# Output projection in rounded passes, pool projections one tile ahead, and the router's order of work

## The diff under test

The output projection takes three passes for each product: both operands are split into a rounded high part and a rest, and high times high, high times rest and rest times high are summed. ScalarE rounds, VectorE subtracts. The high parts of `wout` lie in `ring_low[0]` and `ring_low[4]`, so the loads of GATE_0 and GATE_1 of the first expert move behind the last mixed tile, ahead of DOWN_1. The pool projection of tile 0 is issued ahead of the first scores, and each later one a tile earlier than before. The attention halves of tiles 0 and 3 are projected ahead of the others. The router's transposes of a tile lie between the two column halves of the next tile's projection, and the order of VectorE's router work follows. The ranks and the count of rounds are computed ahead of the gates.

```diff
--- before.py
+++ after.py
@@ -126,6 +126,9 @@
         o += NT * P
         v_prev = ring[5][:, o:o + NT * P].rearrange("p (m n) -> p m n", m=NT)
         wout = [h[:].rearrange("p (k n) -> p k n", k=KC) for h in wout_rows]
+        wout_high_rows, wout_low_rows = (ring_low[0], ring_low[4]), (high_of[1], high_of[2])
+        wout_parts = [[x[:].rearrange("p (k n) -> p k n", k=KC) for x in (wout_high_rows[h], wout_low_rows[h])]
+                      for h in range(2)]
 
         work_0 = lent("work_0", [P, KC * SEQ])
         wp_high = lent("wp_high", [P, KC * SEQ], F32R)
@@ -135,6 +138,7 @@
         x_splits = [sb("x_split0", [P, 2 * KC * CAP], F32R)]
         sb("work_1_end", [P, KC * SEQ - 4 * KC * CAP])
         work_2 = lent("work_2", [P, KC * SEQ])
+        mix_high_rows = lent("mix_high", [P, KC * SEQ], F32R)
         x_splits.append(sb("x_split1", [P, 2 * KC * CAP], F32R))
         y_both = sb("y_both", [CAP, 2 * D])
         gate_parts = sb("gate_parts", [P, NT, 3 * NEP], BF16)
...
@@ -154,7 +157,9 @@
         probsT_rows.append(third[2][:, 3 * D:4 * D])
         probsT_prev = [r[0:PREV, 0:512].rearrange("p (h q) -> p h q", h=4) for r in probsT_rows]
         probsT_own = [r[:, 512:1024].rearrange("p (h q) -> p h q", h=4) for r in probsT_rows]
-        fT = third[2].rearrange("p (k n) -> p k n", k=KC)
+        fT = third[2].rearrange("p (t k n) -> p t k n", t=NT, k=KC)
+        mix_high = mix_high_rows[:].rearrange("p (t k n) -> p t k n", t=NT, k=KC)
+        mix_low = ring_low[3][:].rearrange("p (t k n) -> p t k n", t=NT, k=KC)
 
         parts_of = [(high_of[1], ring[0], high_of[2]),
                     (ring_low[2], ring[3], ring_low[3]),
...
@@ -358,8 +364,6 @@
             sp.dma_start(g_ffn, a["norm_ffn_g"][0].partition_broadcast(P)).then_inc(g_ffn_in, 16)
             for h in range(2):
                 sp.dma_start(wout[h], w_out[:, :, h * COLS:(h + 1) * COLS]).then_inc(wout_in[h], 16)
-            for u in (GATE_0, GATE_1):
-                load(0, u)
             sp.wait_ge(pooled, NG)
             for u in (UP_0, UP_1, DOWN_0):
                 load(0, u)
@@ -372,7 +376,8 @@
                 sp.dma_start(bias_rows[1:NE + 1, 2:4, q, :], down).then_inc(bias_stored, 16)
                 sp.dma_start(bias_rows[1:NE + 1, 4:6, q, :], up).then_inc(bias_stored, 16)
             sp.wait_ge(mixed, NT)
-            load(0, DOWN_1)
+            for u in (GATE_0, GATE_1, DOWN_1):
+                load(0, u)
             sp.wait_ge(bias_stored, 16 * 12)
 
             bias_at = sp.alloc_register("bias_start")
@@ -571,9 +576,28 @@
                                          bias=col(VB_P + g, 1))
                     i.then_inc(proj_set, 1)
 
+            def p_out(g):
+                act.wait_ge(proj, 7 + g)
+                s.activation(pT[:, g, META:], bank[4][:], ACT.Identity, bias=col(VB_P + g, 1)).then_inc(p_set, 1)
+
+            def mix_high_out(m):
+                act.wait_ge(attended, m + 1)
+                s.activation(mix_high[:, m, 0:4, :], bank[7][:].rearrange("p (c q) -> p c q", c=4), ACT.Copy
+                             ).then_inc(mix_high_set, 1)
+
+            def wout_high(h):
+                act.wait_ge(wout_in[h], 16)
+                for p in range(2):
+                    s.activation(half_unit(wout_high_rows[h], p), half_unit(wout_rows[h], p), ACT.Copy
+                                 ).then_inc(wout_high_set, 1)
+
+            p_out(0)
             for m in range(NT):
-
                 for g in range(2):
+                    if g and m:
+                        if m == 1:
+                            act.wait_ge(parts_set, 1)
+                        mix_high_out(m - 1)
                     act.wait_ge(max_set, 2 * m + g + 1)
                     for h in range(HALF * g, HALF * g + HALF):
                         s.activation(probs[:, h, :], bank[h // 2][:, (h % 2) * KEYS:(h % 2 + 1) * KEYS], ACT.Exp,
@@ -581,16 +605,21 @@
                     heads = slice(HALF * g, HALF * g + HALF)
                     s.activation(sink_e[:, heads], sink_e[:, heads], ACT.Exp).then_inc(exp_set, 1)
 
-                act.wait_ge(proj, 7 + m)
-                s.activation(pT[:, m, META:], bank[4][:], ACT.Identity, bias=col(VB_P + m, 1)).then_inc(p_set, 1)
+                if m < NT - 1:
+                    p_out(m + 1)
 
                 for g in range(2):
                     act.wait_ge(probs_T, 2 * m + g + 1)
                     s.activation(probsT_own[g], bank[6 if g == 0 else 1][:].rearrange("p (h q) -> p h q", h=4),
                                  ACT.Copy).then_inc(probsT_set[g], 1)
+                if m == NT - 2:
+                    wout_high(0)
+            mix_high_out(NT - 1)
+            wout_high(1)
             for g in range(NG):
                 act.wait_ge(pooled, g + 1)
-                s.activation(mixT[:, 4 + g, :], bank[2 + g][:], ACT.Copy, scale=col(V_SCALE + g, 1)).then_inc(pooled_set, 1)
+                s.activation(mix_high[:, :, 4 + g, :], bank[2 + g][:].rearrange("p (t q) -> p t q", t=NT), ACT.Copy,
+                             scale=col(V_SCALE + g, 1)).then_inc(pooled_high_set, 1)
 
             def high_part(u, S, landed, buffer, used=None):
 
@@ -775,9 +804,20 @@
                                        in1=pT[:, g, META:L], op0=ALU.mult, op1=ALU.subtract).then_inc(diff_set, 1)
 
             def mix_out_of(m):
-                dve.wait_ge(attended, m + 1)
-                v.tensor_copy(mixT[:, 0:4, m * P:(m + 1) * P], bank[7][:].rearrange("p (c q) -> p c q", c=4)
-                              ).then_inc(mix_set, 1)
+                dve.wait_ge(mix_high_set, m + 1)
+                v.tensor_tensor(mix_low[:, m, 0:4, :], bank[7][:].rearrange("p (c q) -> p c q", c=4),
+                                mix_high[:, m, 0:4, :], ALU.subtract).then_inc(mix_set, 1)
+
+            def wout_low(h, p):
+                dve.wait_ge(wout_high_set, 2 * h + p + 1)
+                v.tensor_tensor(half_unit(wout_low_rows[h], p), half_unit(wout_rows[h], p),
+                                half_unit(wout_high_rows[h], p), ALU.subtract).then_inc(wout_low_set, 1)
+
+            def pooled_low(g):
+                dve.wait_ge(pooled_high_set, g + 1)
+                v.scalar_tensor_tensor(out=mix_low[:, :, 4 + g, :], in0=bank[2 + g][:].rearrange("p (t q) -> p t q", t=NT),
+                                       scalar=col(V_SCALE + g, 1), in1=mix_high[:, :, 4 + g, :], op0=ALU.mult,
+                                       op1=ALU.subtract).then_inc(pooled_set, 1)
 
             for m in range(NT):
 
@@ -794,9 +834,6 @@
                                                 op0=ALU.mult, op1=ALU.max))
                     v.tensor_tensor(sink_e[:, heads], sinks[:, heads], mx[:, heads], ALU.subtract)
                     v.tensor_scalar(negm[:, heads], mx[:, heads], -1.0, None, ALU.mult).then_inc(max_set, 1)
-                if m:
-                    mix_out_of(m - 1)
-
                 for g in range(2):
                     heads = slice(HALF * g, HALF * g + HALF)
                     dve.wait_ge(exp_set, 2 * m + g + 1)
@@ -804,6 +841,10 @@
                     then(v.reciprocal(den[:, heads], den[:, heads]))
                     v.tensor_tensor(probs[:, heads, :], probs[:, heads, :], spread(den[:, heads], KEYS), ALU.mult
                                     ).then_inc(probs_set, 1)
+                    if m and g == 0:
+                        mix_out_of(m - 1)
+                    if m == NT - 1:
+                        wout_low(0, g)
                 for g in range(2):
                     dve.wait_ge(probs_T, 2 * m + g + 1)
                     v.tensor_copy(probsT_prev[g], bank[5 if g == 0 else 0][0:PREV, :].rearrange("p (h q) -> p h q", h=4)
@@ -813,7 +854,11 @@
 
             mix_out_of(NT - 1)
             pool_windows(NG - 2)
+            wout_low(1, 0)
+            wout_low(1, 1)
             pool_windows(NG - 1)
+            for g in range(NG):
+                pooled_low(g)
 
             def low_part(u, S, buffer, pieces=(0, 1)):
 
...
@@ -852,17 +897,12 @@
             dve.wait_ge(g_ffn_in, 16)
             for t in range(NT):
                 residual(t)
+                if t:
+                    top4(t - 1)
                 if t < NT - 1:
                     h_row(t)
-                if t == 1:
-                    dve.wait_ge(parts_set, 1)
-                if t:
-                    f_out(t - 1)
-                    if t < NT - 1:
-                        top4(t - 1)
-            f_out(NT - 1)
+                f_out(t)
             h_row(NT - 1)
-            top4(NT - 2)
             top4(NT - 1)
             v.tensor_tensor(top_e[:], top[:, :, 0:TOPK], top[:, :, 0:1].to_broadcast([P, NT, TOPK]),
                             ALU.subtract).then_inc(top_set, 1)
@@ -879,6 +919,15 @@
             v.tensor_copy(mask_b[:], mask[:]).then_inc(mask_set, 1)
             dve.wait_ge(mask_set, 1)
             then(v.tensor_scalar(mask[:], mask[:], FAR, CAP - FAR, ALU.mult, ALU.add))
+
```

(72 more changed lines are left out.)

## What the kernel has to compute

```python
u = rms_norm(h, norm_mix_g[l])
proj = jnp.matmul(u, w_in[l]) + b_in[l]
...
a = window_attention(q, k, v, attn_sinks[l])
pm = multiscale_pool(p_in, w_pool[l], pool_scale[l])
mix = jnp.concatenate([a, pm], axis=-1)
h = h + jnp.matmul(mix, w_out[l])
f = rms_norm(h, norm_ffn_g[l]).reshape(B * L, D_MODEL)
...
logits = jnp.matmul(h, w_router).astype(jnp.float32) + b_router.astype(jnp.float32)
top_logit, top_idx = lax.top_k(logits, TOP_K)
gates = jax.nn.softmax(top_logit, axis=-1)
...
gate = jnp.minimum(xb @ w_gate[e] + b_gate[e], SWIGLU_LIMIT)
up = jnp.clip(xb @ w_up[e] + b_up[e], -SWIGLU_LIMIT, SWIGLU_LIMIT)
glu = gate * jax.nn.sigmoid(SWIGLU_ALPHA * gate)
return ((up + 1.0) * glu) @ w_down[e] + b_down[e]
```

## Where the time went without the edit

| quantity | value |
|---|---|
| time, median of 3 runs (lowest to highest) | 1407.84 us (1404.11 to 1408.5) |
| profiled execution, its own time | 1407.88 us |
| its span | 1406.0 us |
| PE busy | 1352.9 us (96%) |
| DVE, ACT busy | 1136.1 us, 897.7 us |
| loads of wout: requested after, landed (by the PE waits they end) | 129.2 us; 141.1 and 146.4 us |
| scores of tile 3 done | 121.6 us |
| attention of tile 3 done | 134.2 us |
| output projection, first product to last | 141.1 to 204.5 us |
| PE busy from 220 to 240 us | 5.3 us of 20 |
| PE busy from 300 to 1350 us (expert loop) | 1050.0 us of 1050 |
| chain of waits, share of the span: PE | 94% |

### Its profile

How to read it: one execution, slowest core, us unless ns; L and a number is a source line. 1 busy time by engine, 2 the same in 40 slices (tenths; PEclk the granted TensorE clock), 3 DMA queues, 4 the chain that set the end, 5 groups by cost and what they waited for, 6 DMA issues and landing times.

```text
span 1406.0 us, 18821 instructions
## 1 busy us (share of the span) xinstructions
PE 1352.9 (96%) x6513; PEld 881.1 (63%) x6513; DVE 1136.1 (81%) x1112; ACT 897.7 (64%) x816; POOL 229.6 (16%) x160
## 2 busy tenths in 40 slices
PE   7998995999999999999999999999999999999995
PEld 5787454666666666666666666666666666666663
DVE  6246137788889888888888888888888888888885
ACT  5133104577777777777777777777777777777774
POOL 2100001111111111111111111111111111111110
PEclk9999995999999999999999999999999999999998
DMA  7003813999999999999999999999999999999984
GB/s 246 1 1 101 350 56 143 346 370 371 376 369 375 376 374 374 374 371 373 368 368 364 385 374 374 368 375 368 379 369 376 377 374 374 376 376 371 375 291 139
DMA packets 121321, 452.24 MB, mean 322 GB/s; under 512 B 6713, under 2 KB 9570, under 8 KB 121298
## 3 DMA queue, kind: packets, MB, share of 16 engines
q1 hardware_dynamic: 113778, 425.79, 80.4%
q0 software_dynamic: 6464, 21.96, 6.5%
q10 hardware_dynamic: 1056, 4.19, 0.7%
HBM read 434.22 MB, written 17.70 MB: 321 GB/s over the span
## 4 chain that ended last, share of the span: by engine, by line
PE 94%; DMA 2%; DVE 1%; ACT 1%; issue 1%; SPq 0%; ACTq 0%; POOL 0%; POOLq 0%; DVEq 0%
PE bank L1230 52%; PE bank L1236 26%; PE bank L1156 4%; PE bank L1006 3%; PE bank L1074 2%; PE bank L1026 2%; PE bank L1033 2%; PE bank L1216 2%; DMA wout<-in_w_out 1%; PE bank L1096 1%; PE bank L1095 0%; DMA hx<-sums 0%; PE bank L1104 0%; PE bank L1105 0%; DMA sums<-y_both,to_row 0%
## 5 line engine op out<-in xcount | busy, mean ns | idle before, releaser
L823 DVE TENSOR_TENSOR ring_low<-ring,high_of 128x2048 fp32r<-128x2048 f32 x388 | 867.8, 2284 | 96.0 <-ACT high_of L600 96.0
L600 ACT ACTIVATE high_of<-ring 128x2048 fp32r<-128x2048 f32 x388 | 713.5, 1914 | 0.0
L1230 PE MATMUL bank<-high_of,x_split 128*80 128x512 f32 x2080 | 529.7, 397 | 0.0
L1230 PEld LDWEIGHTS bank<-high_of,x_split 128*80 128x80 f32 x2080 | 298.7, 149 | 166.0 <-issue 10.5
L1236 PE MATMUL bank<-ring_low,x_split 128*80 128x512 f32 x1040 | 284.0, 395 | 0.0
L1230 PE MATMUL bank<-high_of,act_split 128*80 128x512 f32 x1024 | 258.1, 394 | 0.0
L497 POOL TENSOR_TENSOR pace<-steps 1x1 f32<-1x1 f32 x67 | 73.6, 1098 | 1110.3 <-ACT y_both L668 560.0
L1236 PEld LDWEIGHTS bank<-ring_low,x_split 128*80 128x80 f32 x1040 | 154.1, 148 | 86.8 <-issue 0.7
L1230 PEld LDWEIGHTS bank<-high_of,act_split 128*80 128x80 f32 x1024 | 149.0, 148 | 79.5
L668 ACT ACTIVATE y_both<-bank,gate_c 80x512 f32<-80x512 f32 x64 | 40.3, 680 | 199.7 <-PE bank L1236 199.7
L1236 PE MATMUL bank<-ring_low,act_split 128*80 128x512 f32 x512 | 139.2, 394 | 0.0
(11 more groups left out here) (185 smaller groups left out, 742.4 us busy)
## 6 DMA issues: line engine op xcount, KB each, us to landing
ring<-in_w_gate SPq DMA_DIRECT2D x66, 2048.0 KB, 9.8
ring<-in_w_up SPq DMA_DIRECT2D x64, 2048.0 KB, 9.8
ring<-in_w_down SPq DMA_DIRECT2D x64, 2048.0 KB, 9.6
ring<-in_w_in SPq DMA_DIRECT2D x2, 2048.0 KB, 16.7
wout<-in_w_out SPq DMA_DIRECT2D x2, 2048.0 KB, 13.8
bias_use<-bias_rows SPq DMA_DIRECT2D x194, 3.0 KB
hx<-in_x SPq DMA_DIRECT2D x4, 512.0 KB, 4.2
sums<-hx ACTq DMA_DIRECT2D x1, 2048.0 KB, 8.6
```

Source lines behind the costliest of these rows:

```text
L600: s.activation(half_unit(high_of[buffer], p), half_unit(ring[ring_of[u]], p), ACT.Copy).then_inc(high_set, 1)
L823: v.tensor_tensor(half_unit(ring_low[at], p), half_unit(ring[at], p), half_unit(high_of[buffer], p), ALU.subtract).then_inc(low_set, 1)
L1230: mm(bank[first_bank + h][0:CAP, :], x[:, k0 + k, :], wh[:, k, h * COLS:(h + 1) * COLS], start=False, stop=False)
```

## Expected

Latencies were to hold TensorE up to the first expert matmul, with the TensorE-bound expert loop behind keeping its length. Shorter passes against later attention and stores summed to +2 us or slightly more: 1410 us, range 1401 to 1417.

## Timing with the edit

New time over old: 1.006, so slower.

The changed kernel takes 1413.83 us (median of 6 runs, 1412.8 to 1414.23); the kernel before took 1405.57 us beside it (1402.37 to 1408.5). The ratio is 1.006, 95% interval 1.0047 to 1.0073: 8.3 us slower. That lies inside the forecast range of 1401 to 1417 us, 3.8 us above its point of 1410 us.

The account below looks back on a forecast made before the run.

Parts of the forecast that it names:

- the delayed store: Behind the last mixed tile: 10.5 MB instead of 6.3 MB share about 400 GB/s; normed rows land after 26 to 27 us, not 21.
- The passes: Output projection: 48 rounded passes per tile take 11.3 us, 16 f32 products 13.7 us; 9.6 us less for four tiles.
- The attention's end: Tile 3: exponentials wait for wout's first half, copies need VectorE's subtractions; attention ends near 144 us, not 134, mixing starts near 145.
- Sum: Whole kernel: all removed and added time together gives +2 us, slightly more where idle TensorE lowers its clock.
- slightly more: Addition to the +2 us total, where idle TensorE lowers its clock; no size given.
- The wait for VectorE's pool windows: Output projection, before the second half: pooling 3 waits for VectorE, about 4.7 us.
- Routing, ranks and gates: Behind the last mixed tile: residual and routing run sooner, ranks precede gates, some 6 us; the entry also waits for stored rows.
- within 0.3%: Whole kernel: time stays the same within 0.3%, the likeliest outcome, chance 0.44.
- The rival: Expert loop entry: stores do not lose to weight loads, routing sets it 18 us after the last mixed tile; near 1400 us.

## Looking back

### Why the prediction was right, and where it missed

**The main cause.** The larger part of the measured loss of 8.3 us comes from a transfer that other transfers delay. The rounded high parts of the output projection's weights occupy the buffers of two 2 MB weight loads of the first expert (GATE_0 and GATE_1), so that these two loads had to move behind the last mixed tile, beside the stores of the residual and of the normed rows. Storing the normed rows then took 22.8 us from its issue instead of 11.7, and VectorE, which had finished ranks and gates at 221.8 us, idled until 235.5. The kernel before with these two loads moved, and nothing else changed, took 1410.32 us against 1405.9, a ratio of 1.0038 (1.0024 to 1.0051), about 5.3 us: by the ratios nearly two thirds of the loss. In the profiles the wait behind the last mixed tile makes 5.6 of 6.3 us. The second cost, the late attention of tile 3 (below), is no smaller by itself: with the softmax of that tile put first the changed kernel took 7.7 us less. But the shorter output projection pays most of it back: mixing starts 7.6 us later, and the last mixed tile ends only 2.3 us later.

The forecast had the delayed store as its reason for no gain: 10.5 MB instead of 6.3 MB at about 400 GB/s, the store landing 26 to 27 us behind the last mixed tile. It landed 28.5 us behind it (235.3 less 206.8) and the expert loop was entered 28.7 us behind it. The Trainium skill, "DMA: Bandwidth & Descriptors", section "Issuing engines are not separate DMA queues", says that transfers started by the scalar, sync or gpsimd engine run on the same 16 DMA engines and interleave; by that page, putting the stores on ScalarE's queue does not shield them from SyncE's loads, and the traces agree. With one load requested ahead of the stores the rows landed 21.0 us behind that request, with two (the changed kernel with its third load held until the rows were stored) 23.7 us, or 23.5 us where tile 3's softmax was also put first, with three 28.5 us, and 29.3 us in the kernel before with the two loads moved. From its issue the store took 11.7, then 17.8 and 18.0, then 20.4 to 22.8 us.

**The passes.** 16 f32 products of an output tile took 13.7 us; 48 rounded passes were forecast at 11.3 us and took 11.0 in the third tile (186.66 to 198.57 us less 0.87 us of transposes within). That step held, and the saving was slightly larger. The Trainium skill, "FP8 and Floating Point Precision", section "TensorE Precision Notes", states four passes for true FP32; the trace agrees: 13.7 us over 16 products are 0.86 us each, 3.8 times the 0.227 us of a rounded pass (193.87 to 198.18 us, 19 passes). From its first product to its last the stage shrank from 63.4 to 58.1 us.

**The attention's end.** The forecast let ScalarE wait for the first half of the output projection's weights until 126 us, two copies follow until 129.6, attention end near 144 and mixing start near 145. Measured were 127.1, 130.7, 147.3 and 148.7 us. The mechanism was right; two terms were missing.

The first is a pool projection. That of tile 0 now stands ahead of the scores, and that of tile 1 in tile 0's slot: until tile 3's scores TensorE has one projection more to do, 5.7 us. Against the trace of the kernel before the scores were done only 2.9 us later (124.5 us, not 121.6), since that trace lost about 3 us to a low clock (see Sum). The kernel before with only the two loads moved has the same code up to here and kept the full clock (1.00 from 60 to 125 us): there they were done at 118.1 us, 6.4 us sooner than in the changed kernel, of which 0.7 us were there ahead of the first scores. The last projection ended at 116.7 us, not near 114.

The second is the clock. TensorE was busy 3.0 of 10.7 us while it waited for the late softmax, and tile 3's attention then ran at a low clock: its matmuls came every 0.43 us per pair instead of 0.22, granted clock 0.55 from 135.2 to 148.7 us. The forecast had such a loss only as "slightly more", without a size; no run separates what it cost here.

With the softmax of tile 3 put ahead of the rounding and subtracting of those weights, mixing began at 139.0 us and the kernel took 1406.07 us, a ratio of 1.0005 against 1.006. The wait for VectorE's pool windows, put at 4.7 us, took 3.9. The last mixed tile ended at 206.8 us, not near 203: this is a term that was mis-sized, by 3.8 us.

**Routing, ranks and gates.** Some 6 us were forecast to be won and not to matter. The count of rounds was known 11.1 us after the last mixed tile, against 22.0 before, so 10.9 us were won; none of it reached the loop's entry, which was set by the stored rows. The term was too small, and its verdict, off the path, held.

**Sum.** Forecast were +2 us and slightly more; measured were +8.3. In the profiles, the last mixed tile is 2.3 us later (forecast: 1.5 sooner), the wait from there to the entry 5.6 us longer (forecast: about 4), from the entry to the first expert matmul 0.6 us shorter, and the rest 1.0 us shorter: 6.3 us. The medians differ by 2 us more than the profiles, and the trace of the kernel before holds something in this direction, a stretch of low clock at 72 to 79 us. Its windows (us, then busy time and instructions of PE, PEld, DVE, ACT, POOL, then granted clock, DMA share, GB/s), and one entry of its chain of waits:

```profile
70.00:75.00 5.00, 4.90 (x38) 4.69 (x38) 0.00 (x0) 1.33 (x2) 0.00 (x0) 0.74 0.01 3
75.00:80.00 5.00, 5.00 (x15) 3.95 (x15) 3.41 (x13) 2.50 (x13) 0.00 (x0) 0.58 0.00 0
```

```profile
75.87 7.26 PE bank L1033 x24
```

The pool projection there took 7.26 us instead of 5.67. None of the five other traces has a low clock at that place. The forecast was made from that one profile, and took the stretch for a property of the kernel. It also started from 1407.84 us, the median of three runs, where the kernel before took 1405.57 us beside the changed one. So the forecast of 1410 us came within 3.8 us of the time in part by luck: the change itself was put at a quarter of its size (+2 us for +8.3), and a start 2.3 us too high made up for part of it. The time came inside the range, in its upper half, and "within 0.3%", the likeliest outcome by the forecast, did not come true: the time grew by 0.6%.

**The rival.** That the stores would not lose to the loads and routing would set the entry, with 1400 us, did not hold. VectorE was through with ranks and gates 15.0 us after the last mixed tile, sooner than the 18 us that the rival assumed; the stores did lose.

### What to carry to other kernels

A buffer that is borrowed for a split operand can cost a prefetch: ask where the displaced load goes, and what has to land in the same microseconds. A load that the next stage does not need at once is better requested behind the store on which that stage waits than ahead of it; then look at what it runs beside in its new place. Here holding one load of 2 MB brought the entry 4.3 us forward, and 1.6 us of that went to a slower gather. And work put ahead on an engine that is to wait for a DMA (here a rounding ahead of exponentials) makes everything behind it wait for that DMA as well.

### What was not expected of the hardware

- One 2 MB load in flight used the DMA engines as fully as loads and stores together: 410 to 418 GB/s from 207 to 211 us of the kernel before, where it is the only large transfer on its way, and 420 to 424 GB/s from 218 to 234 us of the kernel after. The kernel before still had room. Its windows (the last three columns are granted clock, DMA share, GB/s):

```profile
210.30:213.80 3.50, 3.50 (x19) 3.50 (x17) 3.00 (x6) 0.29 (x2) 0.00 (x0) 0.50 0.56 217
213.80:219.00 5.20, 4.10 (x20) 3.96 (x19) 1.60 (x10) 1.28 (x1) 0.00 (x0) 0.50 1.01 398
```

  Between the load's end and the first store's start the engines are nearly idle (127 and 20 GB/s from 211 to 212 and 212 to 213 us), so a second load fits in there in part: it put the landing of the rows off by 2.5 to 2.7 us (23.5 and 23.7 us behind the request of the loads instead of 21.0), while a third put it off by 4.9 us, about what 2.1 MB take at 420 GB/s (5.0 us).
- TensorE's granted clock fell in the kernel before from 1.00 (60 to 70 us) to 0.74 and 0.58 (70 to 75, 75 to 80 us), with TensorE busy 4.9 and 5.0 of 5 us, so in part at the lower level of 1.2 GHz. The traces of the other five kernels show 1.00 in the same windows. It cost about 3 us: the kernel before with only the two loads moved runs the same code here and was 0.8 us ahead before the stretch, and 3.5 us ahead at the last pool projection (120.0 us, not 123.5). It is no matter of this one execution alone: of the 31 runs of the kernel before, the seven with the lowest mean granted clock, 0.977 as in the profiled one, took 1407.7 us in the median, and the nine with 0.981 or more took 1400.6 to 1404.2 us. What set it off stays open.
- When one of the three late 2 MB loads (DOWN_1) was held back and requested at the loop's entry, the first gather of 80 rows took 5.4 us instead of 3.8 us (5.5 us where the late softmax was repaired too). A load moved out of one store's way can stand in the way of the next transfer.
